# Differential attention: both maps mixed into one weight on VectorE, one value product with V stationary, output projection inside the attention loop

## What was changed

The value product turns round: V is stationary and the weights stream, so the output is feature-major (features on partitions, 256 queries along the row). Before it, VectorE makes one weight out of the two maps: a column-tiled matmul with ones gathers the row sums of both (`zsum`), VectorE forms the ratio -lambda z1/z2 (`z_ops`), a matmul spreads it over all partitions (`ratio_rows`), and VectorE multiplies the second map by it and adds it to the first (`scale_e2`, `weights`). The common factor 1/z1 is left to the head norm, whose epsilon is scaled by z1 squared. The exponentials have a ring of 16 buffers instead of three; the mixing works a group behind the scores, and the end of the head norm two groups behind. The gate is projected feature-major too, the transposes of the gated heads fall away, and the output projection runs as 28 of 32 half tiles inside the loop, with residual, final norm and store; four half tiles come after it. The program of the sync queue loads the residual rows from the start of the loop on and stores each finished tile. Lines taken out are left out of the diff below where the new functions replace them whole; the kernel above has them.

```diff
-NP = NT // 2
-NG_ITERS = 32 * NP
+QB = 256
+NGRP = 32
+NSTEP = 256
+RING = 16
+NIT = 280
 
 
...
-    Eb, _ = sb("Eb", [128, 3, 2, 512], BF16, at=Z_at + 16384)
-    at_t, _ = sb("at_t", [128, 2, 4, 128], F32, at=Z_at + 22528)
-    at_o, _ = sb("at_o", [128, 2, 4, 128], F32, at=Z_at + 26624)
-    yb, _ = sb("yb", [128, NT, 512], BF16, at=sga_at)
+    Eb, _ = sb("Eb", [128, RING, 2, 512], BF16, at=Z_at)
+    oo, _ = sb("oo", [128, 2, QB], F32, at=Z_at + 32768)
+    y1, _ = sb("y1", [128, 2, QB], F32, at=Z_at + 34816)
+    rst, _ = sb("rst", [128, 2, QB], F32, at=Z_at + 36864)
+    sq, _ = sb("sq", [128, 2, QB], BF16, at=Z_at + 38912)
+    cB, _ = sb("cB", [128, 2, QB], BF16, at=Wc_at + 2048)
+    cm, _ = sb("cm", [128, 2, 4, 64], BF16, at=Wc_at + 3072)
+    z1m, _ = sb("z1m", [128, 2, 4, 64], BF16, at=Wc_at + 4096)
+    zr2, _ = sb("zr2", [128, 2, 64], F32, at=Wc_at + 5120)
+    cz, _ = sb("cz", [128, 2, 64], F32, at=Wc_at + 5632)
+    z1c, _ = sb("z1c", [128, 2, 64], F32, at=Wc_at + 6144)
+    z1q, _ = sb("z1q", [128, 2, 64], F32, at=Wc_at + 6656)
+    xr, _ = sb("xr", [128, 4, D], F32, at=sga_at)
...
 
         pe.wait_ge(d_w[0], SLAB_VALUE[6])
         for tt in range(NT):
-            tm_group(96 + tt, 0, tt)
+            fm_group(96 + tt, 0, tt % 4, tt // 4)
 
         pe.wait_ge(d_wpw, 64)
         pe.wait_ge(s_g, 16)
...
             ins.then_inc(s_pw, 1)
 
         def scores(g):
+            r, p = g // 8, g % 8
+            h, qb = r % 4, r // 4
             for kp in range(2):
                 kt = 2 * p + kp
                 for j in range(2):
                     ins = pe.matmul(PA[:, 2 * (g % 2) + j, kp * 256:(kp + 1) * 256],
                                     lhsT=KT[64 * j:64 * j + 64, h, kt * 128:(kt + 1) * 128],
+                                    rhs=QT[64 * j:64 * j + 64, h, qb * QB:(qb + 1) * QB], start=True, stop=True,
                                     skip_group_check=True)
             ins.then_inc(s_sc, 1)
 
+        def zsum(g):
+            r, p = g // 8, g % 8
+            if p == 0 and r >= 1:
+                pe.wait_ge(s_zo, 4 * (r - 1) + 3)
             for kp in range(2):
+                for c in range(4):
+                    ins = pe.matmul(ZB[32 * c:32 * c + 32, :], lhsT=onesz[:],
+                                    rhs=Eb[:, g % RING, :, kp * 256 + 64 * c:kp * 256 + 64 * c + 64],
+                                    start=(p == 0 and kp == 0), stop=(p == 7 and kp == 1), tile_position=(0, 32 * c),
+                                    skip_group_check=True)
+            if p == 7:
+                ins.then_inc(s_z, 1)
+
+        def ratio_rows(r):
+            pe.wait_ge(s_zo, 4 * r + 4)
+            if r >= 2:
+                pe.wait_ge(s_rst, 2 * (r - 2) + 1)
+            pe.matmul(CM, lhsT=ones32[:], rhs=cm[:, r % 2, :, :], start=True, stop=True).then_inc(s_c, 1)
+
+        def mean_square(r):
+            pe.wait_ge(s_cB, min(r + 2, NGRP))
+            pe.wait_ge(s_sq, r + 1)
+            pe.wait_ge(s_zm, 2 * r + 2)
+            pe.matmul(CM, lhsT=onesm[:], rhs=sq[:, r % 2, :], start=True, stop=False)
+            pe.matmul(CM, lhsT=ones32[:], rhs=z1m[:, r % 2, :, :], start=False, stop=True).then_inc(s_ms, 1)
+
+        def pv(r, p):
+            h, g = r % 4, 8 * r + p
+            if p == 0 and r >= 1:
+                pe.wait_ge(s_od, r)
+            if p % 2 == 0:
+                pe.wait_ge(s_w, 4 * r + p // 2 + 1)
+            for kp in range(2):
+                ins = pe.matmul(OB, lhsT=Vg[:, 2 * p + kp, h, :], rhs=Eb[:, g % RING, 0, kp * 256:(kp + 1) * 256],
+                                start=(p == 0 and kp == 0), stop=(p == 7 and kp == 1))
             ins.then_inc(s_pv, 1)
+
+        def out_mm(k, ft, acc):
+            t, hf = k // 2, k % 2
+            ins = pe.matmul(acc, lhsT=yT[:, ft, t * 128:(t + 1) * 128], rhs=wout[:, ft, hf * 512:(hf + 1) * 512],
+                            start=(ft == 0), stop=(ft == 7))
+            if ft == 7:
+                ins.then_inc(s_po, 1)
 
         pe.wait_ge(s_add, 32)
         pe.wait_ge(s_ya, 12)
         scores(0)
         scores(1)
         pe.wait_ge(s_ya, 16)
+        pe.wait_ge(s_mem, 6)
+        for i in range(NIT):
+            b, ph = i // 8, i % 8
+            if i < NSTEP:
+                pe.wait_ge(s_e, i + 1)
+            if i + 2 < NSTEP:
+                scores(i + 2)
+            if ph == 1 and 1 <= b <= NGRP:
+                ratio_rows(b - 1)
+            if i < NSTEP and ph >= 1:
+                if ph == 1:
+                    zsum(i - 1)
+                zsum(i)
+            if ph == 0 and 2 <= b <= NGRP + 1:
+                pv(b - 2, 4)
+                pv(b - 2, 5)
+            if ph == 1 and 2 <= b <= NGRP + 1:
+                pv(b - 2, 6)
+                pv(b - 2, 7)
+            if ph == 4 and 2 <= b <= NGRP + 1:
+                mean_square(b - 2)
+            if ph == 5 and 1 <= b <= NGRP:
+                pv(b - 1, 0)
+            if ph == 6 and 1 <= b <= NGRP:
+                pv(b - 1, 1)
+                pv(b - 1, 2)
+            if ph == 7 and 1 <= b <= NGRP:
+                pv(b - 1, 3)
+            if 8 * b in OUT_AT and ph < 6:
+                k = OUT_AT[8 * b]
+                if ph == 0:
+                    pe.wait_ge(s_y, 4 * (k // 4) + 4)
+                    if k == 0:
+                        pe.wait_ge(d_wout, 16)
+                    else:
+                        pe.wait_ge(s_res, k)
+                for ft in range(sum(OUT_MM[:ph]), sum(OUT_MM[:ph + 1])):
+                    out_mm(k, ft, OP)
+        pe.wait_ge(s_y, 31)
+        for k in range(28, 32):
+            for ft in range(7):
+                out_mm(k, ft, PA[:, k - 28, :])
+        pe.wait_ge(s_y, 32)
+        for k in range(28, 32):
+            out_mm(k, 7, PA[:, k - 28, :])
 
 
     def prog_act():
...
+            act.activation(out=sgb[:, i % 4, i // 4 * 512:(i // 4 + 1) * 512], in_=PA[:, i % 4, :],
+                           func=AF.Silu).then_inc(s_g, 1)
+        def head_factor(r):
+            rb = r % 2
+            act.wait_ge(s_ms, r + 1)
+            if r >= 2:
+                act.wait_ge(s_y1, r - 1)
+            act.activation(out=rst[:, rb, :], in_=CM, func=AF.Ln).then_inc(s_rst, 1)
+            act.wait_ge(s_rst, 2 * r + 1)
+            act.activation(out=rst[:, rb, :], in_=rst[:, rb, :], func=AF.Exp, scale=-0.5).then_inc(s_rst, 1)
+
+        def row_square(t):
+            act.wait_ge(s_res, 2 * t + 2)
+            if t > 0:
+                act.wait_ge(s_f, t)
+
+        act.wait_ge(s_sil, NGR)
+        for i in range(NIT):
+            b, ph = i // 8, i % 8
+            if i < NSTEP:
+                act.wait_ge(s_sc, i + 1)
+                if i >= RING:
+                    act.wait_ge(s_pv, i - RING + 1)
+                act.activation(out=Eb[:, i % RING, :, :], in_=PA[:, 2 * (i % 2):2 * (i % 2) + 2, :], func=AF.Exp,
+                               scale=0.125).then_inc(s_e, 1)
+            if ph == 5 and 2 <= b <= NGRP + 1:
+                head_factor(b - 2)
+            if ph == 7 and OUT_AT.get(8 * b, 0) % 2 == 1:
+                row_square(OUT_AT[8 * b] // 2)
+        row_square(14)
+        row_square(15)
...
+        def z_ops(r):
+            rb = r % 2
+            dve.wait_ge(s_z, r + 1)
+            dve.reciprocal(out=zr2[:, rb, :], in_=ZB[:, 64:128]).then_inc(s_zo, 1)
+            if r >= 2:
+                dve.wait_ge(s_zm, 2 * (r - 2) + 1)
+            dve.tensor_copy(out=z1c[:, rb, :], in_=ZB[:, 0:64]).then_inc(s_zo, 1)
+            dve.wait_ge(s_zo, 4 * r + 1)
+            dve.scalar_tensor_tensor(out=cz[:, rb, :], in0=ZB[:, 0:64], scalar=neglam, in1=zr2[:, rb, :],
+                                     op0=ALU.mult, op1=ALU.mult).then_inc(s_zo, 1)
+            dve.wait_ge(s_zo, 4 * r + 3)
+            dve.tensor_tensor(out=cm[:, rb, :, :], in0=cz[:, rb, :].unsqueeze(1).to_broadcast([128, 4, 64]),
+                              in1=colv[:, MK:MK + 4].unsqueeze(2).to_broadcast([128, 4, 64]),
+                              op=ALU.mult).then_inc(s_zo, 1)
+
+        def ratio_copy(r):
+            dve.wait_ge(s_c, r + 1)
+            dve.tensor_copy(out=cB[:, r % 2, :], in_=CM).then_inc(s_cB, 1)
+
+        def scale_e2(r, d):
+            sl = (8 * r + 2 * d) % RING
+            if d == 0:
+                dve.wait_ge(s_cB, r + 1)
+            e2 = Eb[:, sl:sl + 2, 1, :].rearrange("p s (k q) -> p s k q", k=2)
+            dve.tensor_tensor(out=e2, in0=e2,
+                              in1=cB[:, r % 2, :].unsqueeze(1).unsqueeze(1).to_broadcast([128, 2, 2, QB]),
+                              op=ALU.mult).then_inc(s_tt, 1)
+
+        def weights(r, d):
+            sl = (8 * r + 2 * d) % RING
+            dve.wait_ge(s_tt, 4 * r + d + 1)
+            dve.tensor_tensor(out=Eb[:, sl:sl + 2, 0, :], in0=Eb[:, sl:sl + 2, 0, :], in1=Eb[:, sl:sl + 2, 1, :],
+                              op=ALU.add).then_inc(s_w, 1)
+
```

(149 more changed lines are left out.)

84 lines of the change are left out of this document (14 added, 70 removed).

## What the kernel has to compute

```python
s1 = jnp.einsum("bhqd,bhkd->bhqk", qblk[0], k1) * scale
s2 = jnp.einsum("bhqd,bhkd->bhqk", qblk[1], k2) * scale
w = softmax(s1) - lam * softmax(s2)
o = jnp.einsum("bhqk,bhke->bhqe", w, v)
o = rmsnorm(o, head_g) * (1.0 - lam_init)        # per head, over the 128 value features
y_b = o * silu(b_gate)                           # y_a: the convolution branch, done before
x = x + jnp.einsum("bse,ed->bsd", concatenate([y_a, y_b]), w_out)
return rmsnorm(x, final_norm_g)
```

## Where the time went without the edit

| | before |
|---|---|
| median of 3 runs | 622.23 us (620.99 to 626.57) |
| the profiled execution | 624.59 us, span of its slowest core 623.5 us |
| TensorE busy | 565.8 us (91%) |
| ScalarE busy | 371.9 us (60%) |
| VectorE busy | 244.5 us (39%) |
| GpSimd busy | 179.5 us (29%) |
| granted TensorE clock, slowest core | 0.983 of full speed |
| chain that ended last | ScalarE 34%, TensorE 34%, DMA 12%, issue 8%, VectorE 5% |

### Profiler output for the unedited kernel

How to read it: one execution, slowest core, us unless ns; L and a number is a source line. 1 busy time by engine, 2 the same in 40 slices (tenths; PEclk the granted TensorE clock), 3 DMA queues, 4 the chain that set the end, 5 groups by cost and what they waited for, 6 DMA issues and landing times.

```text
span 623.5 us, 13414 instructions; the slowest of 8 cores (612.2 to 623.5 us)
## 1 busy us (share of the span) xinstructions
PE 565.8 (91%) x4850; PEld 305.4 (49%) x4880; DVE 244.5 (39%) x402; ACT 371.9 (60%) x497; POOL 179.5 (29%) x186
## 2 busy tenths in 40 slices
PE   1785999999999899979899999999999999989884
PEld 0343444444444344434466666666666666644331
DVE  1554312100657798395612222222222222235556
ACT  2535211143323222466299999999999999954333
POOL 2223000000998676260002332333322222220000
PEclk9997999999999989999989999999999999999998
DMA  8796645141200080001550000000000000018884
GB/s 161 218 189 169 172 120 107 34 85 19 50 1 0 2 123 13 2 0 29 163 116 2 2 2 3 3 3 1 3 2 3 2 2 3 2 33 229 240 253 191
DMA packets 14671, 42.86 MB, mean 69 GB/s; under 512 B 2832, under 2 KB 6928, under 8 KB 13328
## 3 DMA queue, kind: packets, MB, share of 16 engines
q1 hardware_dynamic: 11056, 30.40, 16.4%
q0 software_dynamic: 3264, 11.54, 10.9%
q10 hardware_dynamic: 288, 0.07, 0.0%
HBM read 43.04 MB, written 8.39 MB: 82 GB/s over the span
## 4 chain that ended last, share of the span: by engine, by line
ACT 34%; PE 34%; DMA 12%; issue 8%; DVE 5%; POOL 4%; SPq 1%; ACTq 1%; DVEq 0%; POOLq 0%
ACT Eb L417 32%; PE PA L190 17%; PE PB L243 5%; DMA xs<-x 5%; DMA out<-rbuf 5%; POOL QT L649 4%; PE PA L197 3%; PE PA L342 3%; DMA lam<-lk 2%; DVE rbuf L599 1%; PE PA L278 1%; PE PB L278 1%; SPq L719 1%; DVE cT L543 1%; PE PB L307 1%
## 5 line engine op out<-in xcount | busy, mean ns | idle before, releaser
L417 ACT ACTIVATE Eb<-PA 128x1024 bf16<-128x1024 f32 x256 | 235.7, 1121 | 2.2 <-PE PA L291 2.0
L307 PE MATMUL PB<-Vg,Eb 128*128 128x129 bf16 x2048 | 162.1, 223 | 0.3 <-ACT Eb L417 0.3
L307 PEld LDWEIGHTS PB<-Vg,Eb 128*128 128x128 bf16 x2048 | 117.6, 98 | 55.0 <-issue 54.9
L190 PE MATMUL PA<-hT,wsl 128*128 128x512 bf16 x628 | 142.5, 379 | 1.5 <-ACT thb L384 0.8
L291 PE MATMUL PA<-QT,KT 64*128 64x256 bf16 x1024 | 101.6, 273 | 3.0 <-DVE hT L551 2.6
L190 PEld LDWEIGHTS PA<-hT,wsl 128*128 128x128 bf16 x640 | 62.1, 98 | 76.1 <-issue 1.8
L197 PE MATMUL PA<-wsl,hT 128*128 128x512 bf16 x249 | 60.6, 392 | 9.2 <-DMA wsl<-w_in 3.4
L564 DVE RECIPROCAL small<-PB 128x4 f32<-128x4 f32 x32 | 5.8, 183 | 159.2 <-PE PB L307 151.1
L342 PE MATMUL PA<-wout,hT 128*128 128x512 bf16 x250 | 56.3, 379 | 6.2 <-DVE rbuf L593 5.9
L678 POOL TENSOR_TENSOR at_t<-at_o 128x512 f32<-128x512 f32 x16 | 16.6, 1040 | 153.0 <-DVE at_o L572 153.0
L291 PEld LDWEIGHTS PA<-QT,KT 64*128 64x128 bf16 x1024 | 36.4, 93 | 31.8 <-issue 5.1
(11 more groups left out here) (77 smaller groups left out, 512.8 us busy)
## 6 DMA issues: line engine op xcount, KB each, us to landing
xs<-x SPq DMA_DIRECT2D x32, 512.0 KB, 6.2
out<-rbuf SPq DMA_DIRECT2D x16, 512.0 KB, 5.7
wsl<-w_in POOLq DMA_DIRECT2D x7, 1024.0 KB, 12.9
u<-uT SPq DMA_DIRECT2D x32, 64.0 KB, 2.0
wpw<-w_pw POOLq DMA_DIRECT2D x4, 512.0 KB, 11.2
wout<-w_out POOLq DMA_DIRECT2D x1, 2048.0 KB, 15.2
cosT<-c_cos SPq DMA_DIRECT2D x1, 1024.0 KB, 13.5
sinT<-c_sin SPq DMA_DIRECT2D x1, 1024.0 KB, 20.8
```

Of the source, the lines that this page charges most:

```text
L190: ins = pe.matmul(PA[:, g % 4, :], lhsT=wsl[:, slot, dt, col * 128:(col + 1) * 128], rhs=hT[:, dt, tc * 512:(tc + 1) * 512], start=(dt == ...
L307: ins = pe.matmul(PB[:, 2 * st + q2, j * 256:j * 256 + 129], lhsT=Eb[:, g % 3, j, kp * 256 + q2 * 128:kp * 256 + (q2 + 1) * 128], rhs=Vg[: ...
L417: act.activation(out=Eb[:, g % 3, :, :], in_=PA[:, 2 * (g % 2):2 * (g % 2) + 2, :], func=AF.Exp, scale=0.125).then_inc(s_e, 1)
```

## Forecast, written ahead of the run

The prediction took VectorE to bound the loop at 9.3 us per group: 308 us before the loop + 32 x 9.3 + 25 us behind it = 631 us, range 603 to 668, with slower given 0.55.

## Measured

Run time went up by 11.6%.

| | before | changed |
|---|---|---|
| median | 621.61 us of 4 runs (620.23 to 626.57) | 705.1 us of 4 runs (693.39 to 741.97) |
| ratio, 95% interval | 1 | 1.1157 (1.1046 to 1.1267) |
| span of the profiled execution | 623.5 us | 694.6 us |
| first exponential of the loop to the end of the last | 236 us | 352 us |
| behind the last exponential | 77 us | 36 us |

The table's last two rows hold nearly all of the difference of the spans, 71 us: the end got 41 us shorter and the loop 116 us longer; the part ahead of the loop got some 4 us shorter.

A forecast was written before the change was run, and what follows sets the result against it.

The forecast's parts named there:

- VectorE becomes the limit, 9.3 us per group.: Attention loop: mixing 5.5, residual 0.7, half final norm 0.6, small operations 2.0 and ratio wait 0.5 us set VectorE's period.
- seven small operations: VectorE's list per group in the loop: seven small operations, 2.0 us together, from 0.42 us for 256 elements.
- residual and half final norm: VectorE's list per group in the loop: a residual 0.7 us and half a final norm 0.6 us.
- wait for the ratio's trip through TensorE: VectorE's wait per group in the loop while TensorE handles the ratio, put at 0.5 us.
- forecast 631: Whole kernel: 308 us ahead of the loop, 32 groups of 9.3 us, and 25 us behind the last exponential.
- ScalarE gains 1.2 us per group, 8.6 us.: ScalarE in the loop: two 256-element passes of about 0.35 us and half a 1057 ns row square added to 7.4.
- the forecast's faster side: Whole kernel: if operations overlap enough, ScalarE's 8.6 us sets the period, 308 + 275 + 25 = 608 us.
- Mixing operations at 0.69 us.: VectorE in the loop: eight 1024-element operations, 0.69 us each if two-byte pairs go together; unpaired 1.22, one chance in ten.
- Some 77 us behind the loop become 25.: After the last exponential: about 25 us stay, including last group's mixing 7 and value product and norm 5; some 50 go.
- TensorE keeps the loop.: TensorE in the loop: keeps pace if four-way column tiles overlap like score matmuls, four in 0.39 us against one in 0.27.

## Looking back

### Why the prediction had the direction and missed the size

**The main cause.** The change put the mixing, the ratio, the output projection with its row squares and final norms, and ScalarE's part of the head norm into a loop in which ScalarE and TensorE were already busy all the time (79.9 of 80 us each), and the loop grew from 7.4 to 11.1 us per group, 352 us from first exponential to last instead of 236. The end it emptied gave back 41 us. Of the 3.7 us per group, about 1.5 come from the order, which runs show that only move instructions: engines that take their instructions in turn wait for each other round the ratio and round the row square. With the row square later in ScalarE's list and its factor later in GpSimd's the kernel took 666.5 us instead of 695, 10.2 us per group. With the ratio matmul and the group's first row sums a step later too, and VectorE's copy of the product put between making the ratio and taking it back, it took 645.1 us, 9.55 us per group. In these 1.5 us are a granted clock that fell in eight of the twelve groups with a row square (0.2 us, spread over all groups), and some 0.4 us by which GpSimd's square slowed VectorE's first mixing operation. The other 2.1 us, 9.55 instead of 7.4 per group and 69 us over 32 groups, are more than the 41 that the end gave. Leaving out half of VectorE's mixing from that mended kernel took off only 0.6% (640.9 us), so VectorE doesn't hold them; ScalarE, busy 8.9 us per group there, and TensorE, busy 9.0, had 7.4 before, and which of the two holds the 9.55 was not tried. So even without the waits this arrangement is slower than the 622 us before.

**"VectorE becomes the limit, 9.3 us per group."** Its work was priced right in the sum and its waits were not. Work of 8.8 us per group was forecast and 8.8 are in the trace (busy 79% of 11.1 us). That it agrees so well is partly luck: by the timeline the seven small operations took about 2.6 us, not 2.0, the mixing 5.2, not 5.5, and the residual and half final norm, spread over all groups, 1.0, not 1.3. The wait for the ratio's trip through TensorE was put at 0.5 us; the trace has 2.3 us of idle time. Over 27 groups VectorE waited 38.8 us for the ratio and 16.2 us for the value product behind it on TensorE, 1.4 and 0.6 us per group. That one term, the wait round the ratio, is the step that failed: 1.8 us x 32 is 58 us, the bulk of the 64 us between the forecast 631 and the span of 694.6. The 0.5 us is about what a group without a row square shows (0.63 us for the ratio), though not the 0.46 us more for the product, which the sum had at nothing. But TensorE takes the ratio matmul only after its wait for an exponential, and where a row square stands before that exponential on ScalarE, VectorE waited 2.27 to 3.23 us for the ratio. Moving that row square alone took 28 us off.

**"VectorE as the limit" as such** holds only in part. Leaving out four of the eight mixing operations, 2.4 us of VectorE's work per group, brought the changed kernel to 665.0 us, 0.9 us per group; with the row square later the same cut brought 666.5 to 656.3; with the ratio later too, 645.1 to 640.9. Nothing in the loop stands out by far: as soon as VectorE is relieved or both its waits are mended, TensorE is busy 90 to 95% of the time and ScalarE 87 to 93%.

**"ScalarE gains 1.2 us per group, 8.6 us."** Its work came out near that, 8.9 us, and its group did not: in the kernel with both waits mended and half of the mixing left out, its timeline repeats every 9.56 us. Eight exponentials at 0.97 us, where the kernel before did them at 0.92, make 7.8; the two passes of the head factor make 0.8, with 0.3 to 0.4 before them in which ScalarE waits for TensorE's mean square; half a row square makes 0.5, together 9.5. So the forecast's faster side, 608 us with ScalarE as the limit, was not to be had: with both waits mended and half of the mixing gone the kernel still took 640.9 us.

**"Mixing operations at 0.69 us."** Right: 679 ns for 1024 two-byte elements, following each other at 0.60 us. The Trainium skill, "VectorE: DVE Perf Modes" (the perf-mode tier table), gives 1224 ns for 2048 two-byte elements and doubles the rate of tensor_tensor; the trace agrees, since a 512-element operation of four-byte data took 689 ns.

**"Some 77 us behind the loop become 25."** They became 36 us; the gain was 41, not 52. One term of the 25 didn't follow its own price: eight mixing operations at 0.69 us are 5.5 us, not 7. That the projection belongs in the loop is borne out for this kernel: with it put back after the loop, it took 719.7 us in a single run.

**"TensorE keeps the loop."** In the changed kernel TensorE's load did not set the period: with seven of eight output matmuls gone the time stayed at 695.2 us, at a lower granted clock, and moving the row square took off 28 us with all of TensorE's work kept. But that TensorE would stay at the old period doesn't hold: in the kernel with both waits mended it was busy 9.0 us per group (95% of 9.55) at a granted clock of 1.00, where the kernel before has 7.4. So a loop as short as before was not to be had on TensorE either.

### What to carry to other kernels

Work moved off the end into a loop pays only as far as the engines that fill the loop get less of it than the end gives back: count their new instructions, with the waits before them, ahead of all others (here the loop without the avoidable waits was 2.1 us per group longer, against 1.3 us, 41 / 32, that the end gave back). A value that goes from one engine to another and back once per group costs what stands in front of it in each engine's list, not what it computes; read the list, find the wait that comes before it, and see what that wait waits for. When one wait is mended, look at once for what holds the loop next: here 11.1 us became 10.2 with the row square later and 9.55 with the ratio later too, and there two other engines were nearly full.

### What the runs showed of the hardware that was not expected

- A reciprocal of 128x64 elements from PSUM took 0.55 us, a copy of the same size 0.16 us (mean of its group), and a reciprocal of 128x4 in the kernel before 0.18 us.
- The first mixing operation of a group took 1.10 us instead of 0.68 while GpSimd squared a 128x256 tile out of the same memory; where the square fell ahead of it all of its kind took 0.69 us, and the square itself 0.61 us instead of 0.93. The Trainium skill, "SBUF — State Buffer" (SBUF: two separate sides), says that VectorE with two inputs from SBUF and GpSimd share a port pair, and that the one that starts first holds it for its whole instruction while the other waits. The trace agrees that the two disturb each other, but not in how: the mixing operation started first (471.41 against 471.64 us), and both got longer, by 0.42 and 0.32 us.
- With most output matmuls left out the granted clock in the middle of the loop was 0.85 to 0.87 (TensorE busy 60 to 61 of 80 us), in the changed kernel 0.94 to 0.97 (67 to 70 of 80 us), and 1.00 with the row square later (69 of 80 us). These are means over stretches at 1.00 (2.4 GHz) and at 0.50 (1.2 GHz). The loop relieved of TensorE's work got a slower TensorE.
- In the changed kernel the granted clock was 0.50 from 470 to 472 us, some 2 us after TensorE had stood idle 1.74 us; after an idle time of 1.75 us in the group at 420.7 us it stayed at 1.00.
